# A hybrid attention layer on eight cores: norm_g loaded as one row, and the top-k selection's steps placed between the attention's

## The diff under test

The row norm_g is loaded once, into one partition, by a transfer that ScalarE's queue issues; TensorE multiplies it with a row of ones into two banks, and ScalarE copies them over the tile that the broadcast filled (`spread`). The selection becomes seven steps, the first of them in ORDER, the others within the attention's list, ATTENTION, which is now written out by hand for all engines, with each job's reciprocal (`inv`) and `fin` as steps of their own. The scores no longer share memory with the heads' results. `tv` marks the transposed chunks that VectorE copies: 4, 22, 27, 28 and 31 in place of every third (11 of 33). A seventh softmax buffer is added. Some weight splits change engine (QI1's low part and the high parts of KS and Z3 go to VectorE, QB0's low part to GpSimd), two second halves of x tiles are copied by VectorE alone (`xv`), and the 28 warming products become 8 and 8 around the row's. TensorE waits for the window keys' transposes only at the first w job.

```diff
-N_WARM = 28
+N_WARM = 8, 8
...
 ORDER = """
-root.0 scale.0 sq.0 high.dve.SM root.1 low.pool.SM.0 low.pool.SM.1 root.2 low.pool.SM.2 low.pool.SM.3 sq.1 scale.1
-x.0 sq.2 root.3 gains scale.2 sq.3 x.1 sm.0 scale.3 x.2 scale.4 root.4 sq.4 sq.5 scale.5 x.3 root.5 sm.1 x.4
...
-kw.6 kw.7 low.pool.Z3.2 norm.kw.5 tr.kw.2 norm.kw.6 z.2 norm.kw.7 tr.kw.3 tr.kw.6 tr.kw.7 tr.kw.4 tr.kw.5 select
-tr.z.0 z.3 tr.z.1 low.pool.Z3.3
+root.0 scale.0 sq.0 root.1 high.dve.SM low.pool.SM.0 low.pool.SM.1 sq.1 spread root.2 scale.1 x.0 low.pool.SM.2
+low.pool.SM.3 root.3 sq.2 scale.2 sq.3 gains x.1 sm.0 scale.3 xv.2 scale.4 sq.4 sq.5 root.4 scale.5 x.3 root.5 sm.1
...
+tr.qa.0 z.2 bit.0 tr.kw.6 low.pool.Z3.2 tr.kw.7 select.0 tr.kw.5 z.3 tr.z.1 low.pool.Z3.3 tr.kw.4 tr.z.0
+"""
+
+ATTENTION = """
+qk.0 qk.1 qk.2 qk.3 inv.0 t.0 qk.4 qk.5 inv.2 inv.1 t.1 t.2 inv.3 pv.0 qk.6 low.pool.O0.0 low.pool.O0.1
+low.pool.O0.2 select.1 pv.1 t.3 fin.0 pv.2 qk.7 low.pool.O0.3 tv.4 qk.8 inv.5 t.5 pv.3 t.6 fin.1 select.2 qk.9 fin.2
+pv.4 inv.7 inv.4 fin.3 low.pool.O1.0 t.7 low.pool.O1.1 select.3 low.pool.O1.2 t.8 pv.5 qk.10 fin.4 inv.8 pv.6 t.9
+qk.11 pv.7 low.pool.O1.3 inv.9 pv.8 t.10 t.11 inv.6 fin.5 select.4 fin.6 pv.9 qk.12 inv.10 t.12 qk.13 fin.7 qk.14
+inv.12 pv.10 select.5 qk.15 t.13 t.14 fin.8 qk.16 pv.11 inv.11 inv.13 qk.17 fin.9 low.pool.O2.0 low.pool.O2.1 qk.18
+inv.15 fin.10 low.pool.O2.2 inv.14 low.pool.O2.3 fin.11 pv.12 t.15 low.pool.O3.0 pv.13 qk.19 low.pool.O3.1 inv.16
+t.16 low.pool.O3.2 fin.12 low.pool.O3.3 pv.14 qk.20 select.6 fin.13 inv.17 t.17 inv.19 pv.15 fin.14 qk.21 t.18 qk.22
...
+pv.32 fin.31 y.0 ylow.0
 """
...
-        hq = sb("hq_parts", [P, 2, KT, P])
+        o_hq, o_heads = overlay(2 * KT * P, "hq_parts", "o_heads")
...
-        soft += [o_soft[:, b * L:(b + 1) * L] for b in range(2)]
+        soft += [o_soft[:, b * L:(b + 1) * L] for b in range(2)] + [o_heads[:, L:2 * L]]
...
-                sp.dma_start(g_bc, bass.AP(tensor=norm_g.tensor, offset=0, ap=[[0, P], [1, D]])).then_inc(s_gain_x, 16)
...
+            def spread_gain():
+
+                for half in range(2):
+                    act.wait_ge(s_gain_pe, half + 1)
+                    nc.scalar.activation(g_bc[:, half * BANK:(half + 1) * BANK], ps[:, half, :], ACT.Copy).then_inc(s_gain_rows, 1)
+
+            nc.scalar.dma_start(g_bc[0:1, :], bass.AP(tensor=norm_g.tensor, offset=0, ap=[[0, 1], [1, D]])).then_inc(s_gain_x, 16)
...
             def scale_x(n):
+                if n == 0:
+                    dve.wait_ge(s_gain_rows, 2)
                 dve.wait_ge(s_rx, n + 1)
...
-            def select():
+            def select(step):
                 mag = cur.bitcast(F32)
-                count(ALU.is_ge, mag, cnt)
-                count(ALU.is_gt, mag, cnt2)
...
+                if step == 0:
+                    count(ALU.is_ge, mag, cnt)
+                elif step == 1:
+                    count(ALU.is_gt, mag, cnt2)
...
+                elif step == 2:
+                    link(nc.vector.tensor_scalar(tie, score, mag, None, ALU.is_equal))
+                elif step == 3:
+                    link(nc.vector.tensor_tensor_scan(ties_to, tie, tie, 0.0, ALU.add, ALU.max))
+                elif step == 4:
+                    link(nc.vector.scalar_tensor_tensor(out=tie, in0=ties_to, scalar=need, in1=tie, op0=ALU.is_gt,
+                                                        op1=ALU.is_ge))
+                elif step == 5:
+                    link(nc.vector.tensor_scalar(unsel, score, sgn, thr, ALU.mult, ALU.is_le))
+                else:
+                    nc.vector.scalar_tensor_tensor(out=selmask[:, :], in0=unsel, scalar=NEG, in1=tie, op0=ALU.mult,
+                                                   op1=ALU.mult).then_inc(s_sel, 1)
...
-            dve.wait_ge(s_sel, 1)
             dve.wait_ge(s_gate, 3)
...
+            pe.wait_ge(s_warm, 2)
+            warm(N_WARM[0])
+            pe.wait_ge(s_gain_x, 16)
+            for half in range(2):
+                mm(ps[:, half, :], ones[:, :], g_bc[0:1, half * BANK:(half + 1) * BANK], start=True, stop=True)\
+                  .then_inc(s_gain_pe, 1)
+            warm(N_WARM[1])
...
-            pe.wait_ge(s_td, dve_turns(len(turns)))
+            of_slc = [turn_of["tr", u] + 1 for u in key_trs + Q_TRS if u[0] in ("kc", "ks", "qb")]
+            pe.wait_ge(s_td, dve_turns(max(of_slc)))
+            pe.wait_ge(s_ta, max(act_done[k - 1] for k in of_slc))
             for what, n in events:
                 if what == "qk":
...
+                    if n == [job[0] for job in jobs].index("w"):
+                        pe.wait_ge(s_td, dve_turns(len(turns)))
+                        pe.wait_ge(s_ta, all_read)
                     if n == FIRST_A:
                         pe.wait_ge(s_sel, 1)
```

More of the change, by code:

```diff
@@ L149 @@
           "select": "select", "sigmoid": "sigmoid", "pos": "pos", "cmp": "compress", "add": "compress_add",
-          "cmpout": "compress_out", "rows": "q_rows", "gains": "q_gains"}
+          "cmpout": "compress_out", "rows": "q_rows", "gains": "q_gains", "xv": "x", "spread": "spread", "qk": "qk", "t": "t", "tv": "t",
+          "pv": "pv", "inv": "invert", "fin": "finish", "y": "y", "ylow": "y_low", "outb": "out_b"}
 CHUNK_NAMES = "SM QI0 QI1 KC QB0 QB1 KS QA0 QA1 Z0 Z1 KW Z2 Z3 O0 O1 O2 O3".split()
@@ L173 @@
[L173 to L182, removed]
@@ L188 @@
-tr.z.0 z.3 tr.z.1 low.pool.Z3.3
+root.0 scale.0 sq.0 root.1 high.dve.SM low.pool.SM.0 low.pool.SM.1 sq.1 spread root.2 scale.1 x.0 low.pool.SM.2
+low.pool.SM.3 root.3 sq.2 scale.2 sq.3 gains x.1 sm.0 scale.3 xv.2 scale.4 sq.4 sq.5 root.4 scale.5 x.3 root.5 sm.1
+x.4 high.act.QI0 root.6 root.7 sq.6 norm.sm.0 sm.2 low.dve.QI0.0 low.dve.QI0.1 x.5 sq.7 high.act.QI1 norm.sm.1 sm.3
+norm.sm.2 scale.6 low.dve.QI1.0 tr.sm.0 scale.7 qi.0 root.8 tr.sm.1 x.6 sq.8 tr.sm.2 norm.sm.3 sm.4 low.dve.QI1.1
+low.pool.KC.0 scale.8 xv.7 tr.qi.0 sm.5 norm.sm.4 high.act.KC x.8 norm.sm.5 qi.1 low.pool.KC.1 tr.sm.4 low.pool.KC.2
@@ new lines @@
+up.1 add norm.ks.1 bit.24 gate.0 ks.2 bit.23 up.2 tr.ks.0 bit.22 cmpout bit.21 bit.20 norm.up.1 tr.up.0 norm.ks.2
+qb.1 bit.19 norm.up.2 rows.qb.0 tr.ks.2 qa.0 ks.3 tr.up.1 high.dve.QA1 low.dve.QA1.0 up.3 low.dve.QA1.1 rows.qb.1
+tr.kc.0 norm.ks.3 tr.ks.1 bit.18 ks.4 low.dve.Z0.0 high.act.Z0 tr.up.2 norm.up.3 up.4 qa.1 bit.17 low.dve.Z0.1
+tr.ks.3 tr.up.3 norm.ks.4 norm.up.4 ks.5 tr.ks.4 bit.16 bit.15 z.0 up.5 bit.14 rows.qa.0 tr.qb.0 low.dve.Z1.0
+tr.up.4 low.dve.Z1.1 bit.13 norm.ks.5 low.dve.KW.0 high.act.Z1 low.dve.KW.1 norm.up.5 ks.6 up.6 high.act.KW
@@ new lines @@
+norm.ks.6 norm.up.6 rows.qa.1 bit.12 ks.7 bit.11 up.7 tr.ks.5 bit.10 bit.9 norm.ks.7 tr.qb.1 tr.up.5 norm.up.7 z.1
+bit.8 kw.0 kw.1 tr.ks.7 tr.ks.6 bit.7 norm.kw.0 high.act.Z2 bit.6 norm.kw.1 low.pool.Z2.0 low.pool.Z2.1 kw.2 tr.up.6
+low.pool.Z2.2 low.pool.Z2.3 norm.kw.2 kw.3 tr.up.7 bit.5 high.dve.Z3 low.pool.Z3.0 tr.qa.1 norm.kw.3 tr.kw.1 kw.4
+bit.4 kw.5 norm.kw.4 norm.kw.5 bit.3 bit.2 tr.kw.3 tr.kw.0 kw.6 low.pool.Z3.1 kw.7 tr.kw.2 norm.kw.6 bit.1 norm.kw.7
+tr.qa.0 z.2 bit.0 tr.kw.6 low.pool.Z3.2 tr.kw.7 select.0 tr.kw.5 z.3 tr.z.1 low.pool.Z3.3 tr.kw.4 tr.z.0
@@ L189 @@
+fin.25 t.29 pv.27 t.30 fin.26 pv.28 inv.29 tv.31 pv.29 t.32 pv.30 inv.31 fin.27 pv.31 fin.28 fin.29 inv.30 fin.30
+pv.32 fin.31 y.0 ylow.0
 """
@@ L233, in hybrid_layer @@
         assert at[0] <= KT * L
-        hq = sb("hq_parts", [P, 2, KT, P])
+        o_hq, o_heads = overlay(2 * KT * P, "hq_parts", "o_heads")
+        hq = o_hq[:, :].rearrange("p (part k t) -> p part k t", part=2, k=KT)
+        o_nat = o_heads[:, 0:L].rearrange("p (m r c) -> p m r c", m=2, r=NR)
         SLOTS = 3
@@ L300, in hybrid_layer @@
         eye = sb("eye", [P, P])[:, :]
+        ones = sb("ones", [1, P])
         o_kc = sb("kc_nat", [HD, NG, 2, HD])
@@ L323, in hybrid_layer @@
             "s_small", "s_gain_x", "s_eye", "s_cmps", "s_causal", "s_pos"))
-        s_warm = sem("s_warm")
+        s_warm, s_gain_pe, s_gain_rows = (sem(n) for n in ("s_warm", "s_gain_pe", "s_gain_rows"))
         s_ncst = sem("s_ncst")
@@ L345, in hybrid_layer @@
         order = [event(word) for word in ORDER.split()]
+        X_DVE = [int(word[3:]) for word in ORDER.split() if word.startswith("xv.")]
+        T_DVE = [int(word[3:]) for word in ATTENTION.split() if word.startswith("tv.")]
         def split_by(what, engine):
-            return list(dict.fromkeys(e[1][1] for e in order if e[0] == what and e[1][0] == engine))
-        HIGH_POOL = [CH_O0 + n for n in range(N_OUT)]
+            both = order + [event(word) for word in ATTENTION.split()]
+            return list(dict.fromkeys(e[1][1] for e in both if e[0] == what and e[1][0] == engine))
         HIGH_ACT, HIGH_DVE = split_by("high", "act"), split_by("high", "dve")
-        LOW_POOL, LOW_DVE = split_by("low", "pool") + HIGH_POOL, split_by("low", "dve")
+        LOW_POOL, LOW_DVE = split_by("low", "pool"), split_by("low", "dve")
```

(109 more changed lines are left out.)

46 lines of the change are left out of this document (15 added, 31 removed).

## What the kernel has to compute

```python
def rms_norm(x, g):
    y = x * lax.rsqrt(jnp.mean(x * x, axis=-1, keepdims=True) + EPS)
    return y * g

def reference(x, rel_bias, norm_g, w_in, ...):          # x (1, 1024, 1024)
    h = rms_norm(x, norm_g)
    (q_a, c_kv, q_idx, k_idx, w_idx, z_a,
     q_b, k_cmp, v_cmp, k_slc, v_slc, k_win, v_win, g_b, z_b) = split(h @ w_in)
    # a: an indexer scores all keys, the top 256 of each query are kept
    score = einsum('qh,qhs->qs', w_idx, relu(einsum('qhd,sd->qhs', q_idx, k_idx)))
    score = where(causal, score, NEG_INF)
    sel = top_k(score, 256)
    o_a = softmax(q_a k_a + bias, over sel) v_a
    # b: gated sum of three softmaxes: compressed, selected, window of 512
    o_b = g_c * o_c + g_s * o_s + g_w * o_w
    y = concat([o_a * silu(z_a), o_b * silu(z_b)])
    return x + y @ w_out
```

## The kernel as it stood

| what | value |
|---|---|
| time, median of 3 runs | 287.08 us (285.07 to 287.32) |
| the profiled execution | 285.77 us, span 283.7 us on its slowest core |
| busy TensorE, VectorE, ScalarE, GpSimd | 246.7, 194.0, 158.9, 129.0 us |
| counts on VectorE (line 1004) | 33 of 1333 ns, 44.0 us |
| norm_g onto all partitions | 512 KB, 8.7 us from issue to landing |
| mean granted TensorE clock, cores 0 to 7 | 0.939 to 0.957 |

### One profiled run, no edit

The page is one execution under the profiler, slowest core; times in us unless marked ns, Lnnn a source line. Parts: engine busy times, 40 slices in busy tenths (PEclk is TensorE's granted clock), DMA queues, the critical chain, the costliest instruction groups (busy, mean ns, idle before and its releaser), DMA issues.

```text
span 283.7 us, 5194 instructions; the slowest of 8 cores (278.5 to 283.7 us)
## 1 busy us (share of the span) xinstructions
PE 246.7 (87%) x1812; PEld 227.0 (80%) x1812; DVE 194.0 (68%) x428; ACT 158.9 (56%) x485; POOL 129.0 (45%) x156
## 2 busy tenths in 40 slices
PE   7247998998999989999979979990799999999976
PEld 5247997896778989898979979870699998699865
DVE  0157784522749987999999999999766666762331
ACT  3243978743858356758997586550656464741100
POOL 1158567572073039672166268719998006400000
PEclk9557999999999999999999999998599999999969
DMA  6999306244001451090721806988100021000002
GB/s 136 271 338 336 116 0 154 83 150 148 0 3 39 181 180 46 0 298 5 189 106 51 240 18 137 218 211 297 74 1 2 0 80 72 2 1 2 0 0 74
DMA packets 16697, 30.22 MB, mean 107 GB/s; under 512 B 1184, under 2 KB 13344, under 8 KB 15648
## 3 DMA queue, kind: packets, MB, share of 16 engines
q1 hardware_dynamic: 16672, 29.90, 35.1%
HBM read 29.38 MB, written 0.52 MB: 105 GB/s over the span
## 4 chain that ended last, share of the span: by engine, by line
DVE 41%; PE 37%; DMA 7%; ACT 6%; POOL 4%; issue 4%; SPq 1%; DVEq 0%; POOLq 0%; ACTq 0%
DVE selmask L1004 15%; PE ps L1415 10%; DVE w_low L966 6%; PE ps L1389 5%; PE ps L1365 5%; PE ps L1402 5%; DMA w_raw<-in_w_narrow 5%; PE ps L1250 4%; PE ps L1254 4%; DVE score L1074 2%; POOL w_low L672 2%; DVE topk_state L1025 2%; DMA w_raw<-in_w_chunks 2%; DVE w_high L959 2%; DVE topk_state L1023 2%
## 5 line engine op out<-in xcount | busy, mean ns | idle before, releaser
L672 POOL TENSOR_TENSOR w_low<-w_raw,w_high 128x512 fp32r<-128x512 f32 (+1 forms) x40 | 57.4, 1435 | 41.4 <-ACT w_high L747 35.9
L1254 PE MATMUL ps<-w_high,ht_parts 128*128 128x256 f32 (+1 forms) x384 | 51.4, 287 | 0.0
L1254 PEld LDWEIGHTS ps<-w_high,ht_parts 128*128 128x128 f32 x384 | 47.8, 195 | 0.2
L1004 DVE TENSOR_SCALAR_CACHE_REDUCE selmask<-score,topk_state 128x1024 bf16<-128x1024 f32 x33 | 44.0, 1333 | 0.9
L929 ACT ACTIVATE attention<-attention,nmax 128x63 f32<-128x63 f32 (+4 forms) x22 | 15.9, 724 | 24.1 <-DVE nmax L1148 24.0
L1254 PE MATMUL ps<-w_low,ht_parts 128*128 128x256 f32 (+1 forms) x192 | 26.8, 282 | 2.2 <-POOL w_low L672 1.8
L1254 PEld LDWEIGHTS ps<-w_low,ht_parts 128*128 128x128 f32 x192 | 24.4, 192 | 2.5 <-POOL w_low L672 1.9
L734 ACT ACTIVATE junk<-ps 128x64 bf16<-128x64 f32 (+2 forms) x74 | 16.8, 246 | 16.6 <-PE ps L1254 16.5
L747 ACT ACTIVATE w_high<-w_raw 128x2048 fp32r<-128x2048 f32 x11 | 21.3, 1932 | 4.9 <-DMA w_raw<-in_w_chunks 4.9
L954 DVE SCALAR_TENSOR_TENSOR x_in<-x_in,cmp_buffers,g_bcast 128x1024 f32<-128x1024 f32 x9 | 13.7, 1518 | 14.9 <-DMA g_bcast<-in_norm_g 9.3
L1254 PE MATMUL ps<-w_high,hq_parts 128*128 128x256 f32 (+1 forms) x160 | 21.8, 289 | 0.8 <-ACT nat L807 0.8
(11 more groups left out here) (175 smaller groups left out, 567.7 us busy)
## 6 DMA issues: line engine op xcount, KB each, us to landing
w_raw<-in_w_chunks SPq DMA_DIRECT2D x16, 1024.0 KB, 7.6
x_in<-in_x SPq DMA_DIRECT2D x8, 512.0 KB, 13.7
attention<-in_lines SPq DMA_DIRECT2D x8, 256.0 KB, 7.4
w<-in_w_cmp SPq DMA_DIRECT2D x1, 1024.0 KB, 5.8
wo_raw<-in_w_chunks SPq DMA_DIRECT2D x1, 1024.0 KB, 5.8
w_raw<-in_w_narrow SPq DMA_DIRECT2D x1, 896.0 KB, 13.1
attention<-in_lines SPq DMA_DIRECT2D x4, 192.0 KB, 7.2
g_bcast<-in_norm_g SPq DMA_DIRECT2D x1, 512.0 KB, 8.7
```

Of the source, the lines that this page charges most:

```text
L672: nc.gpsimd.tensor_tensor(lo.bitcast(F32R), raw, hi, ALU.subtract).then_inc(s_wlo_pool, 1)
L1004: link(nc.vector.tensor_scalar(selmask[:, :], score, at, start, op, ALU.add, accum_out=into))
L1254: last = mm(bank[:, 0:w.shape[1]], h.bitcast(F32R), w, start=begin, stop=end)
```

## Timing with the edit

New time over old: 0.9864, so faster.

The changed kernel takes 283.21 us (median of 16 runs, 280.16 to 285.62); the kernel before took 286.31 us beside it. The ratio is 0.9864, with a 95% interval of 0.9828 to 0.9899: 1.4% faster, 3.9 us. Ratios leave out slow runs (over 1.5% above the fastest of their kernel, or with one die held at a lower clock) and medians take in all, so the ratio says 3.9 us where the two medians differ by 3.1 us. The prediction was 280.2 us, a gain of 6.9 us.

A forecast was written before the change was run, and what follows sets the result against it. The prediction took TensorE to bound the kernel nearly everywhere, except a hole at 184 to 200 us where the selection runs on VectorE. Its sum was 287.1 - 7.3 + 1.5 - 1 = 280.3; it predicted 280.2 us, range 276 to 284.

The forecast's parts named there:

- The hole of 8.8 us closes but for 1.5 us, minus 7.3: Before the attention, TensorE stands 8.75 us while the selection runs alone on VectorE; spreading its later steps saves 7.3 us.
- VectorE is busy near 40 of the attention's 48 us with the selection in it, so plus 1.5 us of new waits: In the attention, VectorE rises from 32.43 to near 40 of 48 us; logits queue behind selection steps, costing 1.5 us.
- The start brings 1 us: At the start, a 512 KB transfer less brings the narrow weight forward perhaps 1.5 us; gain copies lose part: minus 1.
- The splits exchanged between the engines are even: Weight splits that change engine were taken as even, with no term in the sum.
- The sum: Whole kernel: 287.1 - 7.3 + 1.5 - 1 = 280.3 us, with 280.2 us given as the prediction.
- The rival: In the attention, selection steps hold back logits, 11 us stalls against 8.8 saved, late gain 1: 290.5 us; slower chance 0.04.

## Review

### Why the prediction was right in its direction, and where its sum failed

The measured time, 283.21 us, lies within the predicted range of 276 to 284 us, but near its end. The main cause of the small gain: in the attention, VectorE's operations on 128x1 tensors that read two tensors, four in the selection's second step, were held up by GpSimd's weight splits (the longest two on core 3 took 0.93 and 1.07 us in place of 0.16), the logits behind them came late, TensorE paused 1.4 to 2.5 us at about 200 us, and then its clock fell to the lower level for 10 to 24 us on seven of eight cores. With only those four operations written so that they read one tensor each, the kernel took 274.15 us, where the changed kernel takes 283.21 and the one before 286.31 (ratios to the kernel before 0.958 and 0.986). With GpSimd's splits begun some 10 us later instead, it took 274.44 us. With the splits later and one repeated count of 1.3 us in the same place, it took 281.05 us, with the low clock back. So eight to nine microseconds hung on this one place (2.8% by the ratios, 9.1 us by the medians).

- **"The hole of 8.8 us closes but for 1.5 us, minus 7.3": right, a little large.** From the last projection product to the first window product the median core took 12.0 us before and 6.6 after, 5.4 less; TensorE idles 2.3 us there in place of 8.5. With the selection put back in front of the attention, and everything else as changed, the kernel took 286.19 us, so the relocation is worth 0.9% (0.5 to 1.3%) net of what it loses later.
- **"VectorE is busy near 40 of the attention's 48 us with the selection in it, so plus 1.5 us of new waits": this is the step that failed.** The stretch from the first window product to the first a product grew from 35.4 to 42.7 us, 7.3 us and not 1.5. Idle time of TensorE, which is what was estimated, is 2.2 us of it. The rest is the clock: 16.5 us of the stretch run at 1.2 GHz in place of 4.4. Across the cores of the changed kernel the stretch is 37.4 us with 2.5 us at half clock and 47.3 with 26.5, so by an estimate a microsecond at half clock costs (47.3 - 37.4) / (26.5 - 2.5) = 0.41 us (0.36 to 0.49 with another core in the place of the slower one), and 12.1 more of them cost 5.0 us. The prediction had logits queue behind the steps, but left out both multipliers: it took the steps' durations from a trace in which the small ones ran alone, and counted a pause at its own length.
- **"The start brings 1 us" (1.5 from a 512 KB transfer less, part of it lost to the new copies): too small.** The first projection product begins at 15.8 us in place of 18.4. The 512 KB less brought the narrow weight forward by 3.7 us on core 3 (split at 11.93 in place of 15.68 us), and the second token tile by 3.6 (squared at 8.41 in place of 12.01), so the new copies, which follow that square, delayed nothing that counts. With the old start put back (the broadcast, 28 warming products and no copies) the kernel took 286.47 us and the split waited for its transfer again: the start is worth 1.0% (0.4 to 1.5%), 2.7 us.
- **"The splits exchanged between the engines are even": nearly.** From the first count to the last projection product it is 99.6 us before and 99.1 after, and from the first projection product to the first count 69.2 and 68.2. With 1.0 us less behind the first a product (46.6 and 45.6), these stages, counted as nothing, gave some 2.5 us; what in the change did so was not tried.
- **The sum.** The attention's stretch took 5.8 us more than its term and the closing hole gave 1.9 less; the start gave 1.6 more and the stages counted as nothing 2.5. So the errors cancelled in part: without the gains that the sum had left out or put too low, 4.1 us together, the time would by this estimate have been past 284 us, so that it fell into the range owes something to luck. (The terms add up to 280.3, not 280.2 us.)
- **The rival, in which each of the selection's steps stalls TensorE for its whole length, 11 us in all, and the time is 290.5 us (its terms add up to 290.3):** it named the right place, the steps that hold back logits, but the second step alone did most of the harm. With that step's two-tensor operations rewritten, the other steps still stand among the logits, and TensorE idles 1.2 us in the stretch, which lasts 36.2 us against 35.4 before.

The Trainium skill, "SBUF — State Buffer", section "Who interferes with whom", says that a VectorE instruction with two inputs in SBUF contends with a GpSimd instruction that reads SBUF, and that one with at most one such input outside the two-port modes does not. The same page, section "Summary: rules for kernel authors", says that the second of the two to issue blocks until the first has finished. This case agrees: the held operations end within 0.02 us of GpSimd's, and the one-tensor forms take 0.21 us beside the same splits.

The pause and the low clock go together on nearly every core. Four of the profiled kernels have a pause of 1.0 to 3.8 us at about 200 us (as changed; old start put back; the transposed chunk copied by ScalarE; splits later with a count more). Of their 32 cores, 29 have a fall, on all but one of them during the pause or within 2 us of its end; all 25 cores with a pause of 1.5 us and more are among them. Of the 16 cores of the kernels without such a pause (splits later; one-tensor operations; at most 0.52 us) none has a fall there. (Most cores, 12 of these 16 too, show a short fall of 3.4 us near 190 us, behind three pauses of 0.6, 1.0 and 0.7 us at the attention's start; it is the half clock left in the stretch where the later pause is gone.) That the pause is the cause rests on the added count, which does nothing but hold VectorE. What is not settled is why the clock then stays low for 7 to 24 us while TensorE is busy nearly without a gap, and why three cores, with pauses of 1.02, 1.41 and 1.48 us, were spared.

### What to carry to other kernels

A step moved into a busy stretch doesn't keep the duration that it had alone: look at what GpSimd does there, and write VectorE's small bookkeeping operations with one tensor and scalar operands. When TensorE is the bound, a pause isn't worth its own length: here 1.3 us more work on VectorE made a pause of 2.0 us out of one of 0.5 and cost the kernel 6.6 to 8 us, by what the clock did behind it. After a reordering compare the granted clock by stretch and by core before counting idle time. The metric is the slowest core, and in the profiled execution of the changed kernel that was the core on which the clock stayed low longest.

### What the runs showed of the hardware that was not expected

- A 128x1 VectorE operation on two tensors took 0.16 us alone and, in the changed kernel, up to 1.19 us beside GpSimd's 128x512 splits; written with one tensor it took 0.21 us beside them. This holds for the small operations only: the selection's comparison over 128x1024, which reads one tensor, took 0.75 us in the kernel before with no split beside it, and 1.10 to 1.77 us beside them in the changed kernel.
- The granted clock fell behind a pause of TensorE of only 1.4 to 2.5 us, in a stretch in which it was otherwise busy (9.97 of 12.00 us on core 3 from 190 to 202 us in the changed kernel, the pause included), and came back 10 to 24 us later.
- The changed kernel spreads by 10.4 us over its cores (273.4 to 283.8 us), and 9.9 of them lie in the stretch from the first window product to the first a product: the core of 273.4 us had 2.5 us at half clock in it, the core of 283.8 us had 26.5.
